# HGRN chunk keys: transposed from the feature-major gate chains in place of a second, token-major gate pass

**Profile.** How to read it: one execution, slowest core, us unless ns; L and a number is a source line. 1 busy time by engine, 2 the same in 40 slices (tenths; PEclk the granted TensorE clock), 3 DMA queues, 4 the chain that set the end, 5 groups by cost and what they waited for, 6 DMA issues and landing times.

```text
span 1615.7 us, 20806 instructions; the slowest of 8 cores (1603.6 to 1615.7 us)
## 1 busy us (share of the span) xinstructions
PE 1053.5 (65%) x6612; PEld 543.2 (34%) x6612; DVE 765.9 (47%) x1097; ACT 567.1 (35%) x1154; POOL 387.2 (24%) x392
## 2 busy tenths in 40 slices
PE   3566599744554313424451728689996997999795
PEld 2222134323332113313240304344442553444352
DVE  4213301573565525985766305436665116666213
ACT  5224432462434531104131512235553116444114
POOL 3101111213760269947200012211110110110110
PEclk9988889865555555565655869889998999999898
DMA  7310033212000520000000053256563568654674
GB/s 222 41 26 1 1 38 35 20 14 47 1 1 7 157 45 1 1 1 1 1 2 0 2 124 112 66 65 76 69 76 37 57 65 172 79 75 56 58 70 126
DMA packets 136238, 82.68 MB, mean 51 GB/s; under 512 B 70758, under 2 KB 127202, under 8 KB 136002
## 3 DMA queue, kind: packets, MB, share of 16 engines
q0 software_dynamic: 112688, 47.72, 24.4%
q1 hardware_dynamic: 23442, 33.63, 7.2%
HBM read 111.39 MB, written 13.64 MB: 77 GB/s over the span
## 4 chain that ended last, share of the span: by engine, by line
PE 40%; DVE 23%; ACT 12%; DMA 10%; issue 9%; POOL 4%; DVEq 1%; ACTq 0%; POOLq 0%; SPq 0%
PE ps L310 39%; DVE t L323 16%; ACT t L319 8%; DVE t L334 4%; DMA t<-w_up 3%; ACT t L340 3%; POOL t L323 3%; DVE t L1098 2%; PE ps L315 2%; DMA t<-xtok 1%; DMA t<-w_in 1%; DMA t<-w_out 1%; POOL t L330 1%; DVE t L330 1%; DMA t<-hlbrows 1%
## 5 line engine op out<-in xcount | busy, mean ns | idle before, releaser
L310 PE MATMUL ps<-t,t 128*128 128x512 bf16 (+11 forms) x5074 | 822.8, 330 | 405.2 <-DVE t L323 137.7
L310 PEld LDWEIGHTS ps<-t,t 128*128 128x128 bf16 (+4 forms) x5074 | 407.8, 109 | 811.0 <-issue 511.6
L323 DVE TENSOR_TENSOR t<-t,t 128x512 f32<-128x512 f32 (+10 forms) x357 | 305.6, 858 | 241.0 <-ACT t L319 103.2
L319 ACT ACTIVATE t<-t 128x512 f32<-128x512 f32 (+9 forms) x324 | 213.3, 671 | 350.9 <-DVE t L323 163.5
L340 ACT COPY t<-ps 128x512 f32<-128x512 f32 (+7 forms) x262 | 125.1, 478 | 413.2 <-PE ps L310 230.7
L323 POOL TENSOR_TENSOR t<-t,t 128x1024 bf16<-128x1024 f32 (+8 forms) x163 | 211.9, 1300 | 83.0 <-PE ps L310 48.3
L310 PE MATMUL ps<-t,wdn 128*128 128x512 bf16 (+1 forms) x880 | 166.4, 344 | 24.4 <-DVE t L323 24.4
L334 DVE SCALAR_TENSOR_TENSOR t<-t,t,t 128x1024 f32<-128x1024 f32 (+3 forms) x129 | 154.3, 1196 | 53.5 <-ACT t L319 31.3
L323 DVE TENSOR_TENSOR t<-t,ps 128x128 f32<-128x128 f32 (+3 forms) x192 | 64.9, 378 | 192.7 <-PE ps L315 149.9
L315 PE MATMUL ps<-t,t 128*128 128x128 bf16 (+5 forms) x636 | 75.0, 273 | 105.7 <-POOL t L330 26.6
L310 PEld LDWEIGHTS ps<-t,wdn 128*128 128x128 bf16 x880 | 75.3, 99 | 106.0 <-issue 31.2
(11 more groups left out here) (33 smaller groups left out, 251.0 us busy)
## 6 DMA issues: line engine op xcount, KB each, us to landing
t<-w_up POOLq DMA_DIRECT2D x44, 512.0 KB, 6.2
t<-xtok SPq DMA_DIRECT2D x32, 512.0 KB, 4.9
wdn<-w_down POOLq DMA_DIRECT2D x16, 704.0 KB, 8.1
y<-t SPq DMA_DIRECT2D x16, 512.0 KB, 4.8
t<-w_in POOLq DMA_DIRECT2D x16, 256.0 KB, 4.3
t<-hgs SPq DMA_DIRECT2D x16, 256.0 KB, 3.9
o_hgs<-t POOLq DMA_DIRECT2D x16, 256.0 KB, 3.3
t<-w_in POOLq DMA_DIRECT2D x2, 1024.0 KB, 12.1
```

The costliest lines, as they stand in the source:

```text
L310: return S.op("pe", lambda e: e.matmul(out, lhsT=lhsT, rhs=rhs, start=start, stop=stop, skip_group_check=True, **kw), reads=reads, writes= ...
L319: return S.op("act", lambda e: e.activation(out=out, in_=in_, func=func, **kw), reads=reads, writes=writes)
L323: return S.op(eng, lambda e: e.tensor_tensor(out=out, in0=in0, in1=in1, op=op), reads=reads, writes=writes)
```

**Timings so far.**

| what | value |
|---|---|
| time, median of 3 (lowest to highest) | 1616.32 us (1615.24 to 1619.11) |
| profiled execution, its own time | 1616.82 us |
| its span (slowest of 8 cores) | 1615.7 us |
| TensorE matmul busy | 1053.5 us (65%), 6612 matmuls |
| VectorE / ScalarE / GpSimd busy | 765.9 / 567.1 / 387.2 us |
| chain that ended last, by engine | TensorE 40%, VectorE 23%, ScalarE 12%, DMA 10%, issue 9% |
| mean granted TensorE clock of that core | 0.792 of full speed |

**Reference program.**

```python
f = lb + (1.0 - lb) * jax.nn.sigmoid(f_logit)
logf = heads(jnp.log(f))
k = heads(1.0 - f)
...
def step(S, inp):
    qc, kc, lc, vc = inp
    b = jnp.cumsum(lc, axis=2)
    qd = qc * jnp.exp(b)
    kd = kc * jnp.exp(-b)
    att = jnp.where(mask, jnp.einsum('nhck,nhsk->nhcs', qd, kd), 0.0)
    o = jnp.einsum('nhck,nhkv->nhcv', qd, S) + jnp.einsum('nhcs,nhsv->nhcv', att, vc)
    bl = b[:, :, -1:, :]
    S = (jnp.exp(bl[:, :, 0, :])[..., None] * S
         + jnp.einsum('nhsk,nhsv->nhkv', kc * jnp.exp(bl - b), vc))
    return S, o
```

**Modification.** The token-major pass over the forget logits is taken out, with its two rows of lower bounds, its weight load, its 17 tiles of projection, its chains and its small matmuls. Behind the four heads' feature-major chains, `kT` (already multiplied by exp(-b)) is multiplied by the chunk's `ebl` into `kkT`, one head at a time in two buffers; TensorE transposes `kkT` by 128 tokens, eight transposes into one PSUM bank, and ScalarE copies a bank into `kk_tok`. The 16 sample columns are copied as they are.

```diff
@@ -464,17 +464,6 @@
         R_wtok = Reg()
         wft = [A.alloc([128, 8, 128], BF16) for _ in range(2)]
         R_wft = [Reg(), Reg()]
-        lbbc = A.alloc([128, 512], F32)
-        omlbc = A.alloc([128, 512], F32)
-        R_lbbc = Reg()
-        S.dma("sp", lbbc[:], hlbrows[0].partition_broadcast(128), writes=[R_lbbc])
-        S.dma("sp", omlbc[:], hlbrows[1].partition_broadcast(128), writes=[R_lbbc])
-        tt("dve", lbbc[:], omlbc[:], lbbc[:], ALU.subtract, [R_lbbc], [R_lbbc])
-        act(lbbc[:], lbbc[:], AF.Exp, [R_lbbc], [R_lbbc])
-        ts("dve", lbbc[:], lbbc[:], 1.0, None, ALU.add, None, [R_lbbc], [R_lbbc])
-        recip(lbbc[:], lbbc[:], [R_lbbc], [R_lbbc])
-        ts("dve", omlbc[:], lbbc[:], -1.0, 1.0, ALU.mult, ALU.add, [R_lbbc], [R_lbbc])
-
         w_in_v = w_in.rearrange("(kt p) c -> p kt c", p=128)
 
         S.dma("pool", wtok[:], w_in_v[:, :, 1536:2048], writes=[R_wtok])
@@ -486,48 +475,6 @@
                 mm(PB(pi)[0:R, :], xnT[:, kt, c0:c1], wtok[:, kt, :], kt == 0, kt == 7,
                    [R_xn[ti], R_wtok], [PR[pi]])
             cp("act", v_tok[0:R, ti, :], PB(pi)[0:R, :], [PR[pi]], [R_v[ti]])
-        S.dma("pool", wtok[:], w_in_v[:, :, 1024:1536], writes=[R_wtok])
-        ft_a = [A.alloc([128, 512], F32) for _ in range(2)]
-        ft_k = [A.alloc([128, 512], F32) for _ in range(2)]
-        R_fta = [Reg(), Reg()]
-        R_ftk = [Reg(), Reg()]
-
-        def ft_A(ti):
-            c0, c1 = tile_cols(ti)
-            R = c1 - c0
-            b = ti % 2
-            pi = bank()
-            for kt in range(8):
-                mm(PB(pi)[0:R, :], xnT[:, kt, c0:c1], wtok[:, kt, :], kt == 0, kt == 7,
-                   [R_xn[ti], R_wtok], [PR[pi]])
-            a_ = ft_a[b][0:R, :]
-            k_ = ft_k[b][0:R, :]
-            act(a_, PB(pi)[0:R, :], AF.Exp, [PR[pi]], [R_fta[b]], scale=-1.0)
-            tt("dve", k_, a_, lbbc[0:R, :], ALU.mult, [R_fta[b], R_lbbc], [R_ftk[b]])
-            act(k_, k_, AF.Ln, [R_ftk[b]], [R_ftk[b]], bias=1.0)
-            act(a_, a_, AF.Ln, [R_fta[b]], [R_fta[b]], bias=1.0)
-            tt("dve", a_, k_, a_, ALU.subtract, [R_fta[b], R_ftk[b]], [R_fta[b]])
-            act(k_, a_, AF.Exp, [R_fta[b]], [R_ftk[b]])
-            ts("pool", k_, k_, -1.0, 1.0, ALU.mult, ALU.add, [R_ftk[b]], [R_ftk[b]])
-
-        def ft_B(ti):
-            c0, c1 = tile_cols(ti)
-            R = c1 - c0
-            b = ti % 2
-            a_ = ft_a[b][0:R, :]
-            k_ = ft_k[b][0:R, :]
-            pj = bank()
-            mst = C("msmall", 32)[:, 0:32] if ti == 16 else C("mrev")
-            mm(PB(pj)[0:R, :], mst, a_, True, True, [R_cst, R_fta[b]], [PR[pj]])
-            act(a_, PB(pj)[0:R, :], AF.Exp, [PR[pj]], [R_fta[b]])
-            tt("dve", kk_tok[0:R, ti, :], k_, a_, ALU.mult, [R_ftk[b], R_fta[b]], [R_kk[ti]])
-
-        ft_A(0)
-        for ti in range(1, NTILES):
-            ft_A(ti)
-            ft_B(ti - 1)
-        ft_B(NTILES - 1)
-
         def fm_tile(col0, evac):
             b = fm_tile.n % 2
             fm_tile.n += 1
@@ -609,6 +556,30 @@
                 ts("pool", kT[:, h, c0:c1], fl, -1.0, 1.0, ALU.mult, ALU.add, rb, creg(R_k[h], c0, c1))
             fm_tile(1024 + 128 * h, evac_f)
             f_chains(h)
+
+        kkT = [A.alloc([128, NT], BF16) for _ in range(2)]
+        R_kkT = [Reg(), Reg()]
+        for h in range(4):
+            kb = h % 2
+            tt("dve", kkT[kb][:, 0:2048].rearrange("p (c s) -> p c s", s=64),
+               kT[:, h, 0:2048].rearrange("p (c s) -> p c s", s=64),
+               bc(ebl[:, h, 1:33].unsqueeze(2), [128, 32, 64]), ALU.mult,
+               creg(R_k[h], 0, 2048) + [R_ebl], [R_kkT[kb]])
+            ts("dve", kkT[kb][:, 2048:2064], kT[:, h, 2048:2064], ebl[:, h, 0:1], None, ALU.mult, None,
+               [R_k[h][16], R_ebl], [R_kkT[kb]])
+            cp("dve", kkT[kb][:, 2064:2080], kT[:, h, 2064:2080], [R_k[h][16]], [R_kkT[kb]])
+            for grp, tiles in enumerate(([0, 1, 2, 3, 4, 5, 6, 7], [8, 9, 10, 11, 12, 13, 14, 15], [16])):
+                pi = bank()
+                pv = PBb(pi).rearrange("p (j c) -> p j c", c=128)
+                for j, ti in enumerate(tiles):
+                    c0, c1 = tile_cols(ti)
+                    R = c1 - c0
+                    tr(pv[0:R, j, :], kkT[kb][:, c0:c1], identb[:, :], [R_kkT[kb], R_cb], [PR[pi]],
+                       signal=(j == len(tiles) - 1))
+                R = 32 if grp == 2 else 128
+                nt_ = len(tiles)
+                cp("act", kk_tok[0:R, tiles[0]:tiles[0] + nt_, 128 * h:128 * h + 128], pv[0:R, 0:nt_, :],
+                   [PR[pi]], [R_kk[ti_] for ti_ in tiles])
 
         S.barrier()
         A.l = mark_P1out
```

**Estimate beforehand.** The prediction took the projection stage's parts to run one after another on the chain that ends last. Sum: 1616.3 - 114.2 (gap) + 15.6 (added part) - 1 (rows) = about 1517 us, range 1509 to 1527 us.

**Effect.** Faster: a run takes 6.3% less time than it did.

| kernel | median us | lowest to highest |
|---|---|---|
| before | 1618.16 (8 runs) | 1615.24 to 1622.52 |
| changed | 1516.04 (8 runs) | 1513.20 to 1518.96 |

The ratio is 0.9369, 95% interval 0.9355 to 0.9382: the change is worth 102 us, and the forecast of 1517 us was 1 us off. The profiled execution of the changed kernel took 1510.31 us itself, less than the eight timed ones, so its span is some 6 us shorter than the median tells.

The account below looks back on a forecast made before the run.

Parts of the forecast that it names:

- the gap: Between the v projection's end at 93.55 us and the dense run's start at 207.78 us: 114.2 us, all of it goes.
- The pass is wholly on the path: Between v and the dense run: the token-major gate pass alone fills 114.2 us; dense run should follow v directly, -114.
- The 4.30 us load: Load of the next weights, issued by GpSimd in order behind the gate pass; counted in the 114.2 us that go.
- The tail is wholly on the path, about 16 us: Behind the last head's last product, before a barrier: VectorE 11.6 us for four heads, plus the last head's 4 us.
- The transposes might be slow at the lower clock and set the tail: In the added part: if transposes take twice as long, TensorE sets the tail, 6 to 10 us longer.
- The rows of lower bounds, which no longer load beside v's weights: At the start, beside the load of v's weights: dropping them is worth 0 to 3 us, 1 taken.
- Slower through the clock: Joined v and dense run granted half the clock: about 31 + 92 us more, near 1640 us; chance of slower 0.01.

**Why the prediction was right.**

The main cause of the 102 us is that the token-major gate pass stood alone on the path between the v projection and the dense run: 114.2 us in which TensorE, the engine that the stage needs, waited 39.6 us for VectorE and 15.0 us for weight loads and worked 59.7 us at a granted clock of 0.83. The change takes the pass away and adds a tail of 15 us. Each row of this ladder was measured:

| kernel | ratio to before | gain, times 1618.16 us |
|---|---|---|
| before, weight loads issued early | 0.9905 (0.9883 to 0.9928) | 15 us |
| before, loads early, pass interleaved with u and q, its one GpSimd product moved to VectorE, nothing left out | 0.9593 (0.9555 to 0.9630) | 66 us |
| the change | 0.9369 (0.9355 to 0.9382) | 102 us |
| the change without the products, transposes and copies that it adds | 0.9299 (0.9272 to 0.9325) | 113 us |

So more than half of the gain, 66 of 102 us, was to be had without removing any work, by issuing the pass's loads early (15 us by itself) and by putting its hops between engines beside dense matmuls. The other 36 us came with taking the work itself out, in the main TensorE's: with the pass interleaved, v, pass and dense run took 171.2 us (65.92 to 237.08, TensorE busy 167.4 of them), in the changed kernel 122.2, and of these 49 us the tail takes 15 back.

The forecast was right in its mechanism: the gap goes whole, the tail is paid whole. That it hit to 1 us is partly luck. It forecast 99.6 us off 1616.3; measured were 102.1 us off 1618.16, so a larger gain and a higher median of the kernel before cancelled. Point by point:

**The pass is wholly on the path (right).** The forecast took the 114.2 us from the end of v to the start of the dense run off the time and let the dense run follow v at once. It does: 640 matmuls run from 60.54 to 182.73 us without a gap, and from the first matmul of v to the end of the dense run 116.0 us are gone, 1.7 us more than the gap, because v and the dense run themselves took 31.11 + 92.82 = 123.9 us before and 122.2 us joined. The 4.30 us load counted with the gap was rightly counted: with the loads alone issued early, both load waits vanished and 15 us were won.

**The tail is wholly on the path, about 16 us (right, 15.0 measured).** The step was: four VectorE products at about 2.9 us a head, then 4 us of the last head's transposes and copies. The products took 2288 ns, a head with its two small operations 254.60 - 251.76 = 2.84 us, and from the end of the last head's VectorE work (257.52) to the last copy's end (260.99) it was 3.5 us. With the tail left out, the load behind the barrier started 1.32 us after the last product instead of 16.27 us after the added part's start, so 14.95 us. The Trainium skill, VectorE: DVE Perf Modes, section "The perf-mode tier table", gives 2293 ns for a two-tensor operation of 2048 elements a partition in f32, which has only the slowest mode, and 1224 ns for one in bf16; the trace's 2288 ns agrees with the former, and one factor here, the chunk's decay, is f32.

**The transposes might be slow at the lower clock and set the tail (did not come).** The forecast allowed 6 to 10 us for it. At a granted clock of 0.50, eight transposes took 1.03 us, the same as at 1.00 in the norm, and TensorE was busy 8.3 of the 16 us.

**The rows of lower bounds, which no longer load beside v's weights, worth 0 to 3 us with 1 taken (the range holds, 1 was low).** From the norm's last operation to the first v matmul it went from 62.44 - 47.60 = 14.8 to 11.5 us on the slowest cores, 3.3 us; the medians over eight cores are 13.4 and 10.6 us, 2.8 us. Executions without the rows differ by 2 us in this, so the term is no better known than 1 to 3 us. With the two row loads put back into the changed kernel the median was 16.2 us, more than in the kernel before; there the loads of the first two feature-major weights also go out at that time, and the two were not tried apart. The profile names VectorE as what the v matmuls waited for with the rows put back, 18.4 us; VectorE's operation had long been done, and what came last was the load of v's weights, which landed 16.7 us after its issue at 47.64 us, just before the first matmul at 64.44 us.

**Slower through the clock (did not come).** The feared loss was that the joined run would be granted half the clock. It had 1.00 throughout, against 0.98 for the dense run before; the lower clock, 0.83 on average, had been granted in the pass, where TensorE stood waiting, and not in dense work.

**The sum.** Gap and dense run -116.0, tail +15.0, start of v -3.3 make -104.3 us; the gate chains between the dense run and the tail were another 2 us shorter in the profiled execution (63.4 us, where the slowest cores of the kernel before, of the change without its tail and of the change with the rows put back took 65.4 or 65.5), and the norm ended 1.4 us later. The 2 us are scatter between cores as much as an effect of the change: that part took 63.7 to 65.4 us over the cores of the kernel before, and 63.6 to 65.4 us over those of the change without its tail. The two traces reach the first load behind the barrier 367.47 - 262.39 = 105.1 us apart and end 1615.7 - 1509.3 = 106.4 us apart, so nothing was given back later in them; the medians, over more executions, differ by 102.1.

**What to carry to other kernels.**

Before removing work, ask in which stretch it stands and whether the engine that the stretch needs is waiting: here hiding the same work beside dense matmuls won 66 us, removing it 102. When work is interleaved, look at what else its engines do in program order: one 0.6 us product of each tile, on GpSimd ahead of the weight loads, ate all of the 66 us until it was moved. A tail that is added behind the last head before a barrier costs its full length, so size it by its slowest engine and count only the last head's remainder for the others. Issuing each head's product and transposes right behind that head's gate chain, so that only the last head's stand at the end, was not tried.

**What the runs showed of the hardware that was not expected.**

A short product on GpSimd cost far more than its 0.6 us, because GpSimd also issues the weight loads. With the gate pass interleaved with the dense matmuls, that product, which waits for ScalarE, held each load back until TensorE stood at it: 59.3 us of waits for 7 loads, and 1.0023 of the time before. With the product on VectorE the waits for loads were gone and the ratio was 0.9593. The Trainium skill, DMA: Bandwidth & Descriptors, section "Anatomy of one DMA", says that waits on semaphores are the issuing sequencer's and not the DMA engines'; the timeline of that first kernel agrees, with a load's issue at 151.38 us directly behind the product that waited 5.51 us. These loads turn f32 weights into bf16, and the same page of the Trainium skill, section "SWDGE vs HWDGE vs iDMA", says that a load which converts can only be issued from GpSimd; no run here tried another issuer.

Two row loads of 256 KB each, issued beside v's weights and two early weight tiles, made v's weights land later. From issue to landing the 1024 KB took 8.2 to 11.6 us over the eight cores of the changed kernel (median 9.7), and 11.7 to 16.7 us (median 15.2) with the row loads put back. In another execution without them, that of the change without its tail, it took 8.9 to 12.7 us (median 11.7), so some 2 us of the difference may be scatter.
